# A top-2-of-8 expert stage: an engine loop over groups of four items written out as fifteen items, and one selection moved

## The edit

The loop over groups of four goes: every engine has straight code for 15 items in one chain of nested conditions, each item's numbers (semaphore values, ring slots, table columns) are constants, and the first dead item leaves the chain. The table has 16 columns (15 items and one more) where it had 17. VectorE's selection for the next item's list moves from unit 4 to unit 1 of the item (`LIST` is 5), and TensorE's matmuls with it stay at unit 5.

```diff
-GROUP = 4
-LOOPS = -(-((2 * SEQ + EXPERTS * (P - 1)) // P) // GROUP)
-COLS = GROUP * LOOPS + 1
+ITEMS = (2 * SEQ + EXPERTS * (P - 1)) // P
+COLS = ITEMS + 1
...
+LISTS = 4
...
-    def items(eng, body, hint=False):
+    def items(eng, body):
 
         eng.wait_ge(e_sem["tab"], 1)
 
-        def chain(ii, par):
-            live = eng.value_load(tabi[0:1, 0, ds(ii * GROUP + par, 1)], min_val=0, max_val=1)
+        def chain(it):
+            live = eng.value_load(tabi[0:1, 0, it:it + 1], min_val=0, max_val=1)
             with eng.If(live > 0):
-                body(ii, par)
-                if par < GROUP - 1:
-                    chain(ii, par + 1)
+                body(it)
+                if it < ITEMS - 1:
+                    chain(it + 1)
                 eng.nop()
             eng.nop()
 
-        repeat = nc.Fori(0, LOOPS, engines=bass.OrderedEngineSet([eng.engine]), hint_back_edge=hint)
-        with repeat as ii:
-            chain(ii, 0)
+        chain(0)
...
-    def ring_turn(ii, par, u, more=0):
-
-        n, r = divmod(par * NU + u, RING)
-        return r, ii * RING_USES + (RING0 + n + more)
-
-    def nth(ii, par, each, n):
-
-        return ii * (GROUP * each) + (par * each + n)
+    def ring_turn(it, u, more=0):
+
+        n, r = divmod(it * NU + u, RING)
+        return r, RING0 + n + more
+
+    def nth(it, each, n):
+
+        return it * each + n
...
-        items(pe, item, True)
+        items(pe, item)
...
-                if u == LIST - 1:
-                    selection(ds(ii * GROUP + (par + 1), 1))
+                if u == LIST - 4:
+                    selection(slice(it + 1, it + 2))
                 if u == LIST + 3:
-                    listed((par + 1) % GROUP, nth(ii, par, 1, 2), nth(ii, par, 1, 2), 7)
+                    listed((it + 1) % LISTS, nth(it, 1, 2), nth(it, 1, 2), 7)
```

More of the change, by code:

```diff
@@ L86 @@
 TURN_AT = [FIRST[1] + 1] + FIRST[2:] + [NU - 2]
-RING_USES = GROUP * NU // RING
-FILL_USES = GROUP * EX_CHUNKS // FILLED
-assert GROUP * NU % RING == 0 and GROUP * EX_CHUNKS % FILLED == 0
 LO0, USED0 = 4, 1
@@ L333, in _build @@
     gm = em("gm", [P, 4, P])
-    rows_i = [em(f"rows_i{i}", [P, 1], I32) for i in range(GROUP)]
-    share = [em(f"share{i}", [P, 1]) for i in range(GROUP)]
+    rows_i = [em(f"rows_i{i}", [P, 1], I32) for i in range(LISTS)]
+    share = [em(f"share{i}", [P, 1]) for i in range(LISTS)]
     assert max(fm.at, em.at, asm.at, o0.at, ap_.at, a0t.at) <= nc.sbuf_usable_end, (
@@ L479, in _, with load_expert @@
         load_list("mlp", [W[TR_MLP + n] for n in range(FF_CHUNKS)] * 2, 2)
-        def load_expert(ii, par, row, next_row):
+        def load_expert(it, row, next_row):
             for c in range(EARLY, EX_CHUNKS + EARLY):
-                g = par * EX_CHUNKS + c
+                g = it * EX_CHUNKS + c
                 for G in range(3 * (g - FILLED), 3 * (g - FILLED) + 3):
                     n, r = divmod(G, RING)
-                    sp.wait_ge(ring_lo_ready[r], ii * RING_USES + (RING0 + n + 1))
+                    sp.wait_ge(ring_lo_ready[r], RING0 + n + 1)
                     sp.sem_inc(s_fetch, 1)
@@ L521, in _, with item @@
         sp.dma_start(io["out"][SEQ:SEQ + P, :], io["zeros"]).then_inc(s_out, 16)
-        def item(ii, par):
-            row = sp.value_load(tabi[0:1, 1, ds(ii * GROUP + par, 1)], min_val=0, max_val=TR_END - EX_CHUNKS)
-            next_row = sp.value_load(tabi[0:1, 1, ds(ii * GROUP + (par + 1), 1)], min_val=0,
+        def item(it):
+            row = sp.value_load(tabi[0:1, 1, slice(it, it + 1)], min_val=0, max_val=TR_END - EX_CHUNKS)
+            next_row = sp.value_load(tabi[0:1, 1, slice(it + 1, it + 2)], min_val=0,
                                      max_val=TR_END - EX_CHUNKS)
-            load_expert(ii, par, row, next_row)
+            load_expert(it, row, next_row)
         items(sp, item)
@@ L1211, in turn_tokens, with item @@
             ins.then_inc(E["xturn"], 1)
-        def item(ii, par):
+        def item(it):
             def up(c, i, u):
-                r, ready = ring_turn(ii, par, u, 1)
+                r, ready = ring_turn(it, u, 1)
                 n = EX_COLS[c]
@@ L1221, in up @@
                     k = i * ks + kk
-                    ins = mm3(pe, bank(4 + c % 2, 0, 2 * n), [t[:, k, :] for t in xq[par % 2]],
+                    ins = mm3(pe, bank(4 + c % 2, 0, 2 * n), [t[:, k, :] for t in xq[it % 2]],
                               [t[r][:, kk * 2 * n:(kk + 1) * 2 * n] for t in (ring_hi, ring_lo)], k == 0, k == KC - 1)
@@ L1226, in turn @@
             def turn(c):
-                pe.wait_ge(ex["hm"], nth(ii, par, NC, c + 1))
+                pe.wait_ge(ex["hm"], nth(it, NC, c + 1))
                 for b in range(EX_COLS[c] // P):
@@ L1233, in down @@
             def down(c, i, u):
-                r, ready = ring_turn(ii, par, u, 1)
+                r, ready = ring_turn(it, u, 1)
                 pe.wait_ge(ring_lo_ready[r], ready)
-                pe.wait_ge(ex["h"], nth(ii, par, NC, c + 1))
+                pe.wait_ge(ex["h"], nth(it, NC, c + 1))
                 for q in range(2):
@@ L1244, in item @@
                 if u == 0:
-                    pe.wait_ge(E["xlo"], nth(ii, par, 2, 2))
+                    pe.wait_ge(E["xlo"], nth(it, 2, 2))
                 if u == LIST:
-                    list_tokens(nth(ii, par, 1, 2), ds(ii * GROUP + (par + 1), 1), 7)
+                    list_tokens(nth(it, 1, 2), slice(it + 1, it + 2), 7)
                 if u in TURNS:
@@ L1250, in item @@
                     if half == 0:
-                        pe.wait_ge(E["rows"], nth(ii, par, 1, 2))
+                        pe.wait_ge(E["rows"], nth(it, 1, 2))
                     else:
-                        pe.wait_ge(E["xlo"], nth(ii, par, 2, 3))
-                    turn_tokens(nth(ii, par, 16, 32), half, 7)
+                        pe.wait_ge(E["xlo"], nth(it, 2, 3))
+                    turn_tokens(nth(it, 16, 32), half, 7)
                 if u in TURN_AT:
@@ L1260, in item @@
                     if c == 0 and i == 0:
-                        pe.wait_ge(E["yev"], nth(ii, par, 1, 1))
+                        pe.wait_ge(E["yev"], nth(it, 1, 1))
                     down(c, i, u)
@@ L1512, in tokens_hi, with expert_hi, item @@
             act.activation(dst[0][:, half * 4:half * 4 + 4, :], by_block(b), ACT.Copy).then_inc(E["xhi"], 1)
[L1514 to L1518, removed]
+        def expert_hi(it, u):
+            r, free = ring_turn(it, u)
+            n, s = divmod(it * EX_CHUNKS + u // 3, FILLED)
+            act.wait_ge(raw_full[s], 16 * (AT["exp"].f[s] + n + 1))
             act.wait_ge(ring_used[r], free)
             act.activation(ring_hi[r][:, :], raw_e[s][:, u % 3, :], ACT.Copy).then_inc(ring_hi_ready[r], 1)
-        def item(ii, par):
+        def item(it):
             def gate(c):
                 n = EX_COLS[c]
-                r, done = ring_turn(ii, par, LAST[c], 1)
+                r, done = ring_turn(it, LAST[c], 1)
                 act.wait_ge(ring_used[r], done)
@@ L1531, in turned_h @@
                 n = EX_COLS[c]
-                act.wait_ge(ex["turned"], nth(ii, par, NC, c + 1))
+                act.wait_ge(ex["turned"], nth(it, NC, c + 1))
                 act.activation(ht[c % 2][0][:, 0:n], bank(6, 0, n), ACT.Copy).then_inc(ex["hi"], 1)
@@ L1541, in item @@
                     half = TURNS.index(u)
-                    tokens_hi(xq[1 - par % 2], nth(ii, par, 2, 3 + half), half, 7)
-                expert_hi(ii, par, u + AHEAD)
+                    tokens_hi(xq[1 - it % 2], nth(it, 2, 3 + half), half, 7)
+                expert_hi(it, u + AHEAD)
                 if u in TURN_AT[:-1]:
@@ L1548, in _ @@
         for u in range(AHEAD):
-            expert_hi(0, 0, u)
+            expert_hi(0, u)
         for half in range(2):
@@ L1905, in tokens_lo, with expert_lo @@
                               ).then_inc(E["xlo"], 1)
-        def expert_lo(ii, par, u):
-            r, ready = ring_turn(ii, par, u, 1 - RING0)
-            s = (par * EX_CHUNKS + u // 3) % FILLED
+        def expert_lo(it, u):
+            r, ready = ring_turn(it, u, 1 - RING0)
+            s = (it * EX_CHUNKS + u // 3) % FILLED
             dve.wait_ge(ring_hi_ready[r], ready)
@@ L1913, in expert_lo, with item @@
                               ALU.subtract).then_inc(ring_lo_ready[r], 1)
-        def item(ii, par):
+        def item(it):
             def gated(c):
                 n = EX_COLS[c]
-                dve.wait_ge(ex["sg"], nth(ii, par, NC, c + 1))
+                dve.wait_ge(ex["sg"], nth(it, NC, c + 1))
                 dve.tensor_tensor(hbt[:, 0:n], sgt[:, 0:n], bank(4 + c % 2, n, n), ALU.mult).then_inc(ex["hm"], 1)
@@ L1923, in turned_h @@
                 n = EX_COLS[c]
-                dve.wait_ge(ex["hi"], nth(ii, par, NC, c + 1))
+                dve.wait_ge(ex["hi"], nth(it, NC, c + 1))
```

(36 more changed lines are left out.)

## What the kernel has to compute

```python
SEQ, D_MODEL = 512, 1024
N_EXPERTS, TOP_K, D_FF_EXPERT = 8, 2, 1408

def _swiglu(h, wg, wu, wd):
    return (jax.nn.silu(h @ wg) * (h @ wu)) @ wd

def _moe(h, w_router, wg, wu, wd):
    logits = (h @ w_router).astype(jnp.float32)
    top_v, top_i = lax.top_k(logits, TOP_K)
    gates = jax.nn.softmax(top_v, axis=-1)
    combine = jnp.sum(jax.nn.one_hot(top_i, N_EXPERTS, dtype=jnp.float32) * gates[..., None], axis=-2).astype(h.dtype)
    out = jnp.zeros_like(h)
    for e in range(N_EXPERTS):
        out = out + combine[..., e, None] * _swiglu(h, wg[e], wu[e], wd[e])
    return out
...
        if last:
            hx = hx + gx2 * y
```

## Baseline

| | before |
|---|---|
| median of 3 runs | 2686.26 us |
| profiled execution, its time | 2691.81 us |
| profiled execution, its span | 2690.0 us |
| TensorE matmul busy | 2327.4 us (87%) |
| TensorE weight load busy | 2048.6 us (76%) |
| VectorE busy | 1547.0 us (58%) |
| ScalarE busy | 1332.6 us (50%) |
| GpSimd busy | 282.6 us (11%) |
| mean granted TensorE clock | 0.918 of full speed |

### One profiled run, no edit

The page is one execution under the profiler, slowest core; times in us unless marked ns, Lnnn a source line. Parts: engine busy times, 40 slices in busy tenths (PEclk is TensorE's granted clock), DMA queues, the critical chain, the costliest instruction groups (busy, mean ns, idle before and its releaser), DMA issues. The chain is left out here.

```text
span 2690.0 us, 34582 instructions
## 1 busy us (share of the span) xinstructions
PE 2327.4 (87%) x12696; PEld 2048.6 (76%) x12697; DVE 1547.0 (58%) x2069; ACT 1332.6 (50%) x1914; POOL 282.6 (11%) x226
## 2 busy tenths in 40 slices
PE   5685888887899999999767888888787998998997
PEld 4474777777699999999646788788676787787886
DVE  5616555554344433443555544454537987898997
ACT  5624454444244423332464433443346776776776
POOL 0000333331000000000001322222100000000000
PEclk9887988888999999999887888888878998999999
DMA  8311000010123333333630110002019998998997
GB/s 353 133 48 71 24 24 23 0 71 1 71 95 118 141 119 120 138 118 118 268 130 38 59 54 37 37 37 85 1 43 359 360 351 308 351 349 327 362 354 258
DMA packets 43168, 400.21 MB, mean 149 GB/s; under 512 B 6512, under 2 KB 7408, under 8 KB 12912
## 3 DMA queue, kind: packets, MB, share of 16 engines
q1 hardware_dynamic: 39424, 385.21, 37.3%
q0 software_dynamic: 3600, 13.11, 2.0%
HBM read 387.81 MB, written 11.53 MB: 148 GB/s over the span
## 5 line engine op out<-in xcount | busy, mean ns | idle before, releaser
L542 DVE TENSOR_TENSOR w_lo<-raw,w_hi 128x1024 fp32r<-128x1024 f32 (+2 forms) x277 | 324.6, 1188 | 388.6 <-ACT w_hi L537 388.2
L537 ACT ACTIVATE w_hi<-raw 128x1024 fp32r<-128x1024 f32 (+2 forms) x298 | 297.7, 1015 | 393.0 <-PE ps L384 331.5
L1912 DVE TENSOR_TENSOR w_lo<-raw,w_hi 128x1024 fp32r<-128x1024 f32 x302 | 361.9, 1222 | 62.0 <-ACT w_hi L1520 53.8
L1520 ACT ACTIVATE w_hi<-raw 128x1024 fp32r<-128x1024 f32 x302 | 319.0, 1059 | 81.5 <-PE ps L384 66.1
L829 POOL TENSOR_TENSOR p<-p,rinv 128x768 f32<-128x768 f32 (+2 forms) x136 | 158.5, 1165 | 1309.6 <-DVE rinv L817 1309.6
L384 PE MATMUL ps<-xm_hi,w_hi 128*128 128x384 f32 x704 | 239.2, 340 | 10.7 <-DVE xm_lo L592 10.4
L384 PE MATMUL ps<-w_hi,xq_hi 128*128 128x512 f32 (+1 forms) x576 | 229.9, 399 | 15.4 <-issue 14.0
L384 PE MATMUL ps<-xm_lo,w_hi 128*128 128x384 f32 x704 | 235.7, 335 | 0.0
L384 PE MATMUL ps<-xm_hi,w_lo 128*128 128x384 f32 x704 | 235.7, 335 | 0.0
L384 PE MATMUL ps<-w_hi,xq_lo 128*128 128x512 f32 (+1 forms) x576 | 221.1, 384 | 0.0
L384 PE MATMUL ps<-w_lo,xq_hi 128*128 128x512 f32 (+1 forms) x576 | 221.1, 384 | 0.0
(11 more groups left out here) (316 smaller groups left out, 5558.8 us busy)
## 6 DMA issues: line engine op xcount, KB each, us to landing
raw<-stream SPq DMA_DIRECT2D x199, 1536.0 KB, 8.4
raw_e<-stream SPq DMA_DIRECT2D x33, 1536.0 KB, 8.6
biasb<-bias SPq DMA_DIRECT2D x8, 896.0 KB, 4.5
res<-xT SPq DMA_DIRECT2D x1, 3072.0 KB, 10.7
raw<-fourier SPq DMA_DIRECT2D x2, 1536.0 KB, 8.3
rows<-xt SPq DMA_DIRECT2D x1, 2048.0 KB, 7.5
out<-res_t SPq DMA_DIRECT2D x1, 2048.0 KB, 17.9
rows<-zeros SPq DMA_DIRECT2D x1, 512.0 KB, 8.2
```

The lines of the kernel that those rows point to most:

```text
L537: act.activation(whi[r][:, 0:cols], src, ACT.Copy).then_inc(hi_ready[r], 1)
L542: dve.tensor_tensor(wlo[r][:, 0:cols], src, whi[r][:, 0:cols].bitcast(F32), ALU.subtract).then_inc(lo_ready[r], 1)
L1520: act.activation(ring_hi[r][:, :], raw_e[s][:, u % 3, :], ACT.Copy).then_inc(ring_hi_ready[r], 1)
L1912: dve.tensor_tensor(ring_lo[r][:, :], raw_e[s][:, u % 3, :], ring_hi[r][:, :].bitcast(F32), ALU.subtract).then_inc(ring_lo_ready[r], 1)
```

## Measured

The kernel now needs 1.4% less time.

| | before | after |
|---|---|---|
| median | 2687.64 us (4 runs) | 2651.46 us (4 runs, 2645.69 to 2652.51) |
| ratio to before, 95% interval | | 0.9863 [0.9842, 0.9884] |
| span of the profiled execution | 2690.0 us | 2649.4 us |
| TensorE matmul busy | 2327.4 us | 2310.4 us |
| ScalarE busy | 1332.6 us | 1326.2 us |

The kernel became about 1.4% faster, 36.2 us between the medians, where 25 us were forecast. Single executions of one kernel spread over about 7 us, so the two profiled ones differ by a little more, 40.6 us of span. The 17.0 us less of busy TensorE are the same 12696 matmuls at a higher clock.

What follows compares the result with a forecast made beforehand. The prediction took the expert stage to be bound by TensorE, busy 50.34 of 51.55 us in an ordinary item. Savings of 19.85 us (jumps) + 5 us (clock), about 25 us, gave 2661 us, range 2651 to 2669.

Steps and rivals of the forecast that it cites:

- The loop: Expert items at and behind jumps back: 10.65, 6.95 and 2.25 us too much, together 19.85 us, all saved.
- The selection: Made earlier in each expert item; TensorE waits 13.8 us for it in 11 items; 5 us booked, through the clock.
- The clock: Granted TensorE clock in six or so slow items: half of the 1.55 us difference goes, 5 us more.
- The wait itself: TensorE's wait for the selection at unit 5: a little over half of 1.25 us per item saved.
- The gather: TensorE's wait at unit 19, hanging on GpSimd's order of transfers: most of the saving at unit 5 is given back.
- way to slower: Straight code stops at every item's start as at a jump, 10.65 us at eight starts: about 2771 us; slower, chance 0.02.

## Review

### Why the prediction was wrong: the selection was worth three times its term

The kernel went from 2687.64 to 2651.46 us (ratio 0.9863, interval 0.9842 to 0.9884), where 2661 us were forecast, with a range of 2651 to 2669. The measured median is at the lower end of that range, and by the ratio the 2686.26 us from which the forecast started become 2649.5 us, below it. The direction and both causes were right; one term of the sum was far too small. (An item is one expert's work on up to 128 tokens; TensorE uses the selection at its unit 5 and the rows gathered for the next item at unit 19.)

**What made it faster.** Two costs went, each measured alone, over the eleven item lengths between the first and the last output transfer: 582.76 us before, 546.71 after. With straight code and the selection left at unit 4 they take 562.15 us, so taking out the loop's jumps is worth 20.6 us; moving the selection on top of that is worth 15.4 us, and 3.1 us more in the first item. In the other order the shares are 12.3 us for the selection and 23.8 for the loop, as in the loop the gather takes back more. In whole kernels, straight code with the late selection ran at 0.9931 of before, the loop with the early selection at 0.9948, both together at 0.9863.

**The loop: 19.85 us forecast, 20.6 us measured, right.** The forecast took what three long items had above an ordinary item: the two behind a jump back, and the one behind the first of these, whose rows came late. With one live jump in place of two (groups of eight) 9.3 us went, and with none 20.6. In straight code with constants and the late selection the items kept the 49.9 to 51.55 us of the ordinary ones before (one took 52.75, with a wait for rows), so register arithmetic was no cost on the path. At the jump TensorE stood still for 7.82 us and waited for nothing that the profile shows; ScalarE stood for 5.25 us too and then loaded a table for 1.28 us, a load that the straight code does not have there. ScalarE's part did not hold TensorE up: in that item TensorE waited for nothing else but the selection, 1.6 us.

```profile
2251.44 1.28 ACT L1520 ACT_TABLE_LOAD   x1 [5.25 <-issue]
```

The Trainium skill, page "Runtime: NRT & Kernel Launch", section "Instruction fetch mechanics", says that a taken branch whose target is outside the current fetch window stalls the engine until the target is fetched. The stop at the jump and its absence in straight code agree. In the trace of the kernel before, six packets of instructions arrived in the 22 us around each of the two jumps (2240 to 2262 and 2456 to 2478 us), and one or two in 22 us around the starts of four ordinary items. That the time is the fetch itself was not measured apart.

**The selection: 5 us forecast, 15.4 us measured; this is the step that failed.** The forecast left it only half of the clock's price in six items, 5 us, and counted the saved wait as nothing in the sum, as the gather would take most of it back. What the three parts came to:

- The clock, the larger miss. I let half of the difference between items of 51.55 us (clock 0.97) and 50.00 us (clock 1.00) vanish, without a reason for the half. All of it did. With the selection late and no jump anywhere, seven of eleven items still ran at 0.97 and took 51.45 to 52.75 us; with it early and no jump, all ran at 1.00. Seven times 1.6 us are 11 us, where 5 were forecast. The late selection caused the fall: a wait of 1.09 us and ten small matmuls with it, and the granted clock then read 0.52, close to the lower level of 1.2 GHz; 128x512 matmuls took 0.63 us and not 0.39. The Trainium skill, page "TensorE: Matmul & The Clock Gate", section "What's actually happening", states that the throttled clock is the default and activity releases it; a fall behind a stretch of little work agrees.
- The wait itself. I expected a little over half of 1.25 us per item to be saved, as the transposes of the same unit would then wait for VectorE. They do, but only for 0.3 us. With the clock held, an item went from 49.9 to 49.0 us: 0.9 us, or 10 us in eleven items.
- The gather. I said that most of this second saving would be given back at unit 19, where TensorE needs the next item's rows, and gave it no place in the sum. In the kernel after seven items wait there, 6.3 us in total. With the gather issued ahead of the wait for the previous output transfer every item took 49.0 us, and the eleven took 539.19 us, so these waits cost 7.5 us. About 2 us of that kind the straight code with the late selection had already (items of 52.75 and 50.6 us where 51.5 and 49.9 are usual). So the move gave back about 5.5 of 10 us: a little more than half, and 4.5 us stayed. For what TensorE waited before, I took four waits from a row that adds up matmuls and weight loads; its matmuls had waited once, for 2.0 us behind the first jump.

Together these are 11 + 10 - 5.5 = 15.5 us, which accounts for the 15.4 us measured.

**The rivals.** The forecast's way to slower, that straight code stops at each item's start as it did at a jump, did not come: in the kernel after none of the eleven items is longer than 50.5 us. (It would have cost nine starts and not the eight that were counted, for 2782 and not 2771 us.) The weight transfers did not set the length of the items either: items of 49.0 us ran with the DMA engines 0.98 busy.

### What to carry to other kernels

In this kernel, whose loops hold four or eight items of code in a turn, a jump back cost about ten microseconds. Such a price is read off by comparing the items behind the jump with the others, and a doubled group shows it cheaply. Where two kinds of ordinary items differ by their granted clock, look for a short wait of TensorE just ahead of the fall: here its price was the wait and the slow matmuls behind it, and removing the wait took both. What a shorter path gains is limited by the next wait on it; measure that wait by relaxing it alone, before the gain is booked as lost.

### What the runs showed of the hardware

A wait of TensorE of 1.1 us at unit 5, with eight small matmuls and two transposes behind it, was followed by half clock in most items but not in all: in straight code with the late selection four of eleven items with such a wait kept 1.00. Waits for the gather at unit 19 never brought the clock down in the kernel after, where they lasted up to 1.3 us. In the loop with the early selection three waits of about 1.9 us there were followed by a clock of 0.50, and three of 1.6 to 1.8 us were not. What tells the items with a fall from the others was not tried.
